# The output product of a hybrid decoder layer in plain fp32 instead of in high and low halves

## What was changed

The output product multiplies the raw weight units with `merged` itself: 32 matmuls of fp32 operands, 128 x 128 by 128 x 512, in the same order of blocks. The splits of its four weight units (ScalarE and GpSimd) and of the merged rows (VectorE) go, and the buffers `out_hi` with them. TensorE waits for `merged_ready` and for the load of the unit instead. Since one of the freed buffers lay in `tmp4`, this place moves from 16th to 11th in the ring of places, and piece 10 is loaded into it as soon as the merge has ended instead of after the output product.

```diff
--- before.py
+++ after.py
@@ -151,7 +151,6 @@
         tmp = tmp4[:, 0:3, :]
         w_bd = tmp4[:, 3, :].rearrange("p (n c o) -> p n c o", n=2, c=LRU_CH)
 
-        out_hi = [again(f"out_hi_{n}", [P, UNIT], at)[:] for n, at in enumerate((qk_at, tmp_at, y_at, dn_at))]
         small = sb("small", [P, 512])
         ident = sb("ident", [P, P])
         alpha_ident = sb("alpha_ident", [P, P])
@@ -265,7 +264,7 @@
             r_ready v1_psum v1_ready o_psum o_sq oss_psum o_rms ya_ready sv_psum sv_ready y_lo_ready
             z_psum z_log z_sp z_masked r_psum r_min att_ready yb_psum yb_ready
             xc_ready lru_gate lru_log_a lru_a lru_var lru_b gelu_ready yc_ready gates_ready
-            up_psum merged_ready merged_split mix_psum ln_var ln_rstd x1_ready x1T_psum x1T_ready x1T_last rt_psum sm_in sm_exp mask_ready pos_psum rounds_ready
+            up_psum merged_ready mix_psum ln_var ln_rstd x1_ready x1T_psum x1T_ready x1T_last rt_psum sm_in sm_exp mask_ready pos_psum rounds_ready
             pick_ready pick_gate_ready gathered xgT_act xgT_dve used y0_psum pickT_psum pickT_ready
             slots_moved h_silu h_ready hT_psum hT_ready y_hi_ready scattered_0 scattered_1 seeded y_final
             dve_order act_order pool_order""".split()}
@@ -316,7 +315,7 @@
             return ring[:, n % RAW_SLOTS // 2, n % 2 * UNIT:(n % 2 + 1) * UNIT]
 
         def hi_place(n):
-            return w_hi[:, n % HI_SLOTS, :] if n < OUT0 else out_hi[n - OUT0]
+            return w_hi[:, n % HI_SLOTS, :]
 
         def ring_half(slot, half):
             return ring[:, slot, half * UNIT:(half + 1) * UNIT]
@@ -324,8 +323,8 @@
 
         places = [ring_half(3, 0), ring_half(4, 1), ring_half(3, 1), flat(dn[:, 6:8, :]), ring_half(5, 0),
                   ring_half(4, 0), ring_half(2, 0), ring_half(2, 1), ring_half(5, 1), flat(tmp4[:, 2:4, :]),
-                  ring_half(0, 0), ring_half(0, 1), ring_half(1, 0), ring_half(1, 1), flat(dn[:, 0:2, :]),
-                  flat(tmp4[:, 0:2, :]), flat(xin[:]), flat(dn[:, 4:6, :]), flat(dn[:, 2:4, :])]
+                  flat(tmp4[:, 0:2, :]), ring_half(0, 0), ring_half(0, 1), ring_half(1, 0), ring_half(1, 1),
+                  flat(dn[:, 0:2, :]), flat(xin[:]), flat(dn[:, 4:6, :]), flat(dn[:, 2:4, :])]
 
 
         LN2_PLACE = HALVES % PLACES
@@ -428,8 +427,9 @@
             sp.wait_ge(S["merged_ready"], N_UPS)
             load_half(8)
             load_half(9)
+            load_half(10)
             sp.wait_ge(S["mix_psum"], 2 * TC)
-            for k in range(10, 16):
+            for k in range(11, 16):
                 load_half(k)
             sp.wait_ge(S["x1_ready"], TC)
             load_half(16)
@@ -539,7 +539,7 @@
             pool.wait_ge(S["yb_psum"], 1)
             for n, w in ((0, ln1_g), (1, ln1_b)):
                 pool.dma_start(ln_gb[:, n, :], w[0].partition_broadcast(P)).then_inc(S["ln_in"], 16)
-            for n in range(UP0 + 2, N_DENSE):
+            for n in range(UP0 + 2, OUT0):
                 split_lo(n)
 
             for c in range(TC):
@@ -729,15 +729,6 @@
             split_hi(UP0 + 4)
             gate_sigmoid(2)
             split_hi(UP0 + 5)
-
-            act.wait_ge(S["y_split"], 3)
-            split_hi(OUT0)
-            split_hi(OUT0 + 1)
-            act.wait_ge(S["up_psum"], N_UPS)
-            split_hi(OUT0 + 2)
-            act.wait_ge(S["merged_split"], 2)
-            split_hi(OUT0 + 3)
-
 
             nc.scalar.preload_act_table_set("natural_log_exp_and_others")
 
@@ -1071,23 +1062,16 @@
 
             pe.wait_ge(S["unit_read"], N_ALL - CONV_UNITS)
             for kh in range(2):
-                pe.wait_ge(S["merged_split"], kh + 1)
+                pe.wait_ge(S["merged_ready"], N_UPS - 1 + kh)
                 for c in range(TC):
                     for n in range(2):
                         u = OUT0 + 2 * kh + n
-                        wh, wl = (t.rearrange("p (k n) -> p k n", k=4)
-                                  for t in (hi_place(u), w_lo[:, u % RAW_SLOTS, :]))
-                        mh, ml = (t[:, 4 * kh:4 * kh + 4, c * P:(c + 1) * P] for t in (xh, xl))
-                        pe.wait_ge(S["hi_ready"], u + 1)
+                        wait_unit_loaded(pe, u)
+                        w = raw_unit(u).rearrange("p (k n) -> p k n", k=4)
                         for k in range(4):
-                            for part in (mh, ml):
-                                mm(bank(2 * c + n), part[:, k, :], wh[:, k, :],
-                                   start=(kh == 0 and k == 0 and part is mh), stop=False,
-                                   skip_group_check=True)
-                        wait_lo(u)
-                        for k in range(4):
-                            last = mm(bank(2 * c + n), mh[:, k, :], wl[:, k, :], start=False,
-                                      stop=(kh == 1 and k == 3), skip_group_check=True)
+                            last = mm(bank(2 * c + n), merged[:, 4 * kh + k, c * P:(c + 1) * P], w[:, k, :],
+                                      start=(kh == 0 and k == 0), stop=(kh == 1 and k == 3),
+                                      skip_group_check=True)
                         if kh == 1:
                             last.then_inc(S["mix_psum"], 1)
 
@@ -1452,12 +1436,6 @@
             split_y(2)
             for i in range(2, N_UPS):
                 merge(i)
-                if i >= N_UPS - 2:
-                    half = slice((i % 2) * 1024, (i % 2 + 1) * 1024)
-                    step(copy(flat(xh[:])[:, half], flat(merged)[:, half]))
-                    step(tt(flat(xl[:])[:, half], flat(merged)[:, half],
-                            flat(xh[:])[:, half].bitcast(F32), ALU.subtract), "merged_split")
-
 
 
             dve.wait_ge(S["ln_in"], 16 * 2)
```

## What the kernel has to compute

```python
def hybrid_mixer(x, w_in, ..., w_merge, b_merge, w_out):
    ...
    gates = sigmoid(x @ w_merge + b_merge).reshape(B, T, 3, D)
    merged = (gates[:, :, 0] * (y_a @ w_up_dn) + gates[:, :, 1] * (y_b @ w_up_sb)
              + gates[:, :, 2] * (y_c @ w_up_lru))
    return merged @ w_out                    # (256 x 1024) @ (1024 x 1024)

def reference(x, ...):
    mix = hybrid_mixer(x, ...)
    x = layer_norm(DEEPNORM_ALPHA * x + mix, ln1_g, ln1_b)
    ffn = grouped_moe(x, ...)                # router, top-1 group, top-2 of 16 experts
    return layer_norm(DEEPNORM_ALPHA * x + ffn, ln2_g, ln2_b)
```

## Where the time went without the edit

| | |
|---|---|
| median of 3 runs | 586.72 us |
| the profiled execution's own time | 587.73 us |
| its span in the profile | 586.0 us |
| TensorE matmul, busy | 535.4 us (91%) |
| VectorE / ScalarE / GpSimd, busy | 234.3 / 213.2 / 230.5 us |
| moved by DMA | 147.77 MB, mean 252 GB/s |

### One profiled run, no edit

One profiled execution on the slowest core, in us unless ns is written; L12 is line 12 of the kernel. 1 busy time (PEld: TensorE's weight loads), 2 busy tenths in 40 slices (PEclk: granted clock), 3 DMA queues, 4 the chain that ended last, 5 costly groups with the idle time before them and its releaser, 6 DMA issues.

```text
span 586.0 us, 8344 instructions
## 1 busy us (share of the span) xinstructions
PE 535.4 (91%) x3417; PEld 397.1 (68%) x3417; DVE 234.3 (40%) x351; ACT 213.2 (36%) x255; POOL 230.5 (39%) x199
## 2 busy tenths in 40 slices
PE   4999999999999999999877963999999999999981
PEld 3999979999998988888876863433543444344330
DVE  3499526522212992263879355120211112011106
ACT  3253793342455648679831151010101101010102
POOL 7377796745335866464999630000000000000000
PEclk9999999999999999999889965999999999999996
DMA  8755543442323542337659487499999999999981
GB/s 239 220 171 157 177 145 84 132 144 73 120 97 97 176 150 83 110 106 260 229 229 372 202 336 309 180 425 421 422 420 422 422 420 422 419 422 421 422 358 72
DMA packets 54365, 147.77 MB, mean 252 GB/s; under 512 B 4942, under 2 KB 35895, under 8 KB 42039
## 3 DMA queue, kind: packets, MB, share of 16 engines
q1 hardware_dynamic: 52950, 145.93, 65.8%
q0 software_dynamic: 288, 1.05, 0.6%
q10 hardware_dynamic: 1088, 0.26, 0.2%
HBM read 146.18 MB, written 1.05 MB: 251 GB/s over the span
## 4 chain that ended last, share of the span: by engine, by line
PE 62%; POOL 7%; DVE 6%; DMA 5%; ACT 4%; issue 2%; DVEq 0%; ACTq 0%; POOLq 0%
PE ps L1142 25%; PE ps L837 12%; POOL w_lo L523 7%; PE ps L848 6%; DMA ring<-in_moe_w_dram 5%; PE ps L1127 3%; PE ps L808 3%; PE ps L1165 2%; PE ps L964 2%; PE ps L957 2%; ACT w_hi L559 1%; PE ps L1084 1%; PE ps L1089 1%; DVE qk L1410 1%; PE ps L1034 1%
## 5 line engine op out<-in xcount | busy, mean ns | idle before, releaser
L523 POOL TENSOR_TENSOR w_lo<-ring,w_hi 128x512 fp32r<-128x512 f32 x136 | 183.4, 1380 | 104.6 <-ACT w_hi L559 104.2
L837 PE MATMUL ps<-xh,w_hi 128*128 128x256 f32 x480 | 122.2, 293 | 5.4 <-ACT w_hi L559 4.3
L837 PE MATMUL ps<-xl,w_hi 128*128 128x256 f32 x480 | 118.4, 285 | 0.0
L837 PEld LDWEIGHTS ps<-xh,w_hi 128*128 128x128 f32 x480 | 93.2, 194 | 7.6 <-issue 5.1
L837 PEld LDWEIGHTS ps<-xl,w_hi 128*128 128x128 f32 x480 | 93.4, 195 | 0.5 <-issue 0.5
L1142 PE MATMUL ps<-ring,qk 128*64 128x512 f32 x320 | 84.3, 593 | 0.2 <-DMA ring<-in_moe_w_dram 0.2
L559 ACT ACTIVATE w_hi<-ring 128x2048 fp32r<-128x2048 f32 x36 | 68.9, 1914 | 30.8 <-PE ps L848 18.6
L848 PE MATMUL ps<-xh,w_lo 128*128 128x256 f32 x480 | 64.6, 285 | 0.0
L848 PEld LDWEIGHTS ps<-xh,w_lo 128*128 128x128 f32 x480 | 60.1, 191 | 0.5 <-POOL w_lo L523 0.2
L1142 PEld LDWEIGHTS ps<-ring,qk 128*64 128x64 f32 x320 | 27.0, 137 | 44.7 <-issue 44.3
L1142 PE MATMUL ps<-ring,yT 128*64 128x512 f32 x168 | 49.8, 596 | 0.2 <-ACT yT L781 0.2
(11 more groups left out here) (311 smaller groups left out, 869.0 us busy)
## 6 DMA issues: line engine op xcount, KB each, us to landing
ring<-in_moe_w_dram SPq DMA_DIRECT2D x61, 1024.0 KB, 18.9
dn<-in_moe_w_dram SPq DMA_DIRECT2D x20, 1024.0 KB, 20.8
ring<-in_w_in_dram SPq DMA_DIRECT2D x18, 1024.0 KB, 5.8
ring<-in_w_merge_dram SPq DMA_DIRECT2D x12, 1024.0 KB, 5.3
tmp<-in_moe_w_dram SPq DMA_DIRECT2D x10, 1024.0 KB, 19.0
xin<-in_moe_w_dram SPq DMA_DIRECT2D x5, 1024.0 KB, 21.9
ring<-in_w_out_dram SPq DMA_DIRECT2D x4, 1024.0 KB, 5.5
ring<-in_w_up_dn_dram SPq DMA_DIRECT2D x2, 1024.0 KB, 5.1
```

The source lines that it names most:

```text
L523: last = nc.gpsimd.tensor_tensor(w_lo[:, n % RAW_SLOTS, part], raw_unit(n)[:, part], hi_place(n)[:, part].bitcast(F32), ALU.subtract)
L837: mm(dst[j], wh[:, k, o:o + P], rhs[:, k, :], start=(k == 0 and rhs is x_hi and j % 2 == 0), stop=False, skip_group_check=True)
```

## Expected

TensorE was taken as the limit only in part, with VectorE's chain after the product. The product's end, 312.4 + 27.9 + 0.16 = 340.4, put the last quarter 1.9 us later: 586.7 + 1.9 = 588.6; predicted 588.5 us, range 586.3 to 590.4.

## Timing with the edit

The kernel needs nearly the same time, 0.24% more.

The kernel after took 588.67 us (median of 20 runs, 587.35 to 590.30) against 587.16 us for the kernel before (20 runs, 586.02 to 588.52). The ratio is 1.0024 with a 95% interval of 1.0014 to 1.0034: slower by 1.4 us (0.8 to 2.0). The forecast was 588.5 against 586.7.

The account below looks back on a forecast made before the run.

Parts of the forecast that it names:

- the product could start at the end of the last up product: Start of the output product: with all splits of the stage removed, it could begin near 312.4 us instead of 314.2.
- one record follows another after 0.436 us: Output product on TensorE: two records per fp32 matmul, so 64 records take 27.9 us against 21.8 us before.
- VectorE would be done with the first row half when the last quarter came: End of the output product: VectorE's first row half is done before it picks up the last quarter, 1.9 us later.
- the removed splits lay under the stage and give nothing beyond the earlier start: Output product stage: split work taken from POOL and ACT was hidden there and gains only the earlier start.
- everything behind the product moves by the same amount: After the output product: transposes, router, gather and the expert stage at 420 GB/s all move 1.9 us later.
- the clock might fall later and give 2.8 us back in the transposes and the router: Transposes and router: TensorE's clock falls later, they run at twice the speed, total 585.8 us; no separate chance given.

## Looking back

### Why the prediction was right, and by how much it was off

The main cause: the plain fp32 product takes TensorE 27.5 us where the three fp32r products took 21.8 us, and only 4.2 us of waits go with the splits, so that 1.5 us are left. The trace records each plain matmul of 512 columns as two, one following the other after 0.429 us, so one plain matmul costs 0.86 us against 3 x 0.227 = 0.68 us for the three it replaces. 32 x 0.18 = 5.7 us. With eight of the plain matmuls left out, the product was 6.87 us shorter and the kernel 7.2 us faster, so what this product takes longer, the kernel takes longer, to within the noise of the runs.

The stage from the end of the up products to VectorE's pick-up of the last quarter was 25.99 us before and 27.51 after. Before, 21.8 us of it were matmuls, 1.7 us the gap ahead of the product and 2.0 us waits for GpSimd's low halves (1.8 in the second block, 0.2 in the sixth). The last 0.5 us were the pipeline's tail and VectorE, which was still at the third quarter for 0.3 us after the fourth was ready. After, there is nothing but matmuls. The difference is 1.5 us; the runs show 1.4 (0.8 to 2.0).

- That the product could start at the end of the last up product: right. Its matmuls followed at 313.23 with no gap.
- That one record follows another after 0.436 us: 1.5% too long. It was worked out from four records with their pipeline tail, of which the busy time was rounded to 0.1 us. The 64 records show 0.429, which is 27.5 us and not 27.9. This term is the one mis-sized. It made the forecast 1.9 us where the stage shows 1.5, and put the likeliest outcome just over 0.3% where the measured one (0.24%) lies just under it. That 588.5 came within 0.2 us of the measured 588.67 is in part luck: the sum started from 586.7, the median of three runs, where twenty gave 587.16, and this made up for the step that was too long.
- That VectorE would be done with the first row half when the last quarter came: right. It was through with that half's layer norm at 338.2 and waited 1.1 us for the last quarter, where in the kernel before TensorE's last quarter waited for VectorE. The first half's own two quarters came 0.6 and 1.1 us later than before, 0.7 of it by the later start of the product.
- That the removed splits lay under the stage and give nothing beyond the earlier start: right in its outcome (the 2.0 us of waits for low halves were counted apart), but it left out how they acted. The gap was no matter of VectorE's own work. With VectorE's splits put back and GpSimd and ScalarE idle, the cast took 0.69 and the subtraction 1.23 us, no gap came back, and the time was that of the kernel after (ratio to before 1.0022). With ScalarE's and GpSimd's splits put back too, the same two took 1.67 and 2.19 us, TensorE waited 0.9 us, and the ratio rose to 1.0058; ScalarE was idle during the slow cast in both traces that have it, so the slowing is GpSimd's. The Trainium skill, page "SBUF — State Buffer", section "Who interferes with whom", says that a VectorE instruction with two SBUF inputs contends with a GpSimd instruction that reads SBUF, as do VectorE copies and casts in a two-port mode. The traces agree, with 2.19 against 1.23 us for the subtraction and 1.67 against 0.69 for the cast, save for one addition with two SBUF inputs that took 1.23 us beside GpSimd; which mode the cast was in they do not show.
- That everything behind the product moves by the same amount, as the expert stage's transfers start with the first use of a place: right. The experts' stream ran at about 420 GB/s before and after, the router's last part took 3.58 us in both, and the places were full before the experts began. With the old order of the places and the old moment of the loads the kernel took 588.56 us, the same as the 588.67 of the kernel after.
- That the clock might fall later and give 2.8 us back in the transposes and the router: it didn't, but only just. The clock fell at about 345.1 us against 341.2 (worked out from its mean in slices of 0.5 us), the product having ended at 340.7 against 338.2, and the last transposes began at 345.09, so that they and the router's second part ran at half (1.2 GHz), 1.99 and 3.58 us as before. With eight matmuls left out the clock fell 0.4 us into the same transposes, and they took 1.79 us. What moved was the rise, within the gather: 5.74 us against 6.56 in the two traces, and 5.3 to 6.0 in the other variants. This is as large as half of the effect under study, and a comparison of two traces by their spans alone would have read it as part of the change.

The Trainium skill, page "FP8 and Floating Point Precision", section "TensorE Precision Notes", says that true fp32 takes four passes through the array. The traces come near to it if an fp32r matmul takes one, which no run shows by itself: 0.859 us for a plain matmul of 512 columns against 0.227 for one in fp32r is 3.8 times.

### What to carry to other kernels

Three fp32r products cost 0.68 us where one plain fp32 product costs 0.86 (128 x 128 by 128 x 512 at 2.4 GHz), so the split pays on TensorE by a fifth, as long as nobody waits for the halves. Where a stage is short and starts right behind another one, count the waits for the split operands against that fifth; here they ate 3.7 of 5.7 us, and a late VectorE 0.3 more. An engine whose own work looks too long may be slowed by a neighbour, so compare the same instruction with the neighbour idle before its work is put down as the cause.

### What the runs showed of the hardware that was not expected

GpSimd's subtractions slowed VectorE's instructions of 128 x 1024 elements from and to SBUF by 0.8 to 1.1 us each: the cast from 0.69 to 1.67 us, the subtraction from 1.23 to 2.19, the merge's addition from 1.23 to between 2.00 and 2.30. Not every one was hit: one such addition with GpSimd at work took 1.23 us, as without, and the merge's step that reads one operand from PSUM took 1.22 to 1.23 us with GpSimd at work and without.

TensorE's granted clock in the lead-in, after 4 us of idle, fell ahead of the matmuls in two traces and within them in four, and the end of the up products lay between 311.7 and 313.9 us over the six; four of them (311.7, 312.0, 312.4 and 313.2) came from kernels whose instructions on TensorE are the same up to there. The whole time goes with the mean granted clock of an execution: of the 20 runs of the kernel after, the 8 with a mean granted clock of at most 0.960 had a median of 589.6 us and the 12 with 0.965 or more one of 588.2, a difference as large as the change's. Effects of 1 us have to be read from the length of their own stage, or from the medians of many runs.
